# Output projection taken tile by tile from two weight pieces, with the second norm of the first tile issued beside the second tile

### What is the reference?

```python
def trunk_layer(x, mod, states, p, pos):
    sh1, sc1, g1, sh2, sc2, g2 = jnp.split(mod[:, None, :].astype(x.dtype), 6, axis=-1)
    h = rmsnorm(x, p['norm1_g']) * (1.0 + sc1) + sh1
    mix, new_states = mixer(h, states, p, pos)      # ends in concatenate([y_ret, y_ssd, y_lru]) @ p['w_out']
    x = x + g1 * mix
    h = rmsnorm(x, p['norm2_g']) * (1.0 + sc2) + sh2
    x = x + g2 * conv_ffn(h, p)
    return x, new_states

def conv_ffn(h, p):
    u = dwconv(h @ p['ffn_w_up'], p['ffn_conv_w'], p['ffn_conv_b'])    # width 3 along the tokens
    val, gate = jnp.split(u, 2, axis=-1)
    return (jax.nn.silu(gate) * val) @ p['ffn_w_down']
```

### Which lines change?

The projection's weights come as two pieces of 512 columns in place of eight of 128. Its blocks are ordered tile by tile, so the first tile's sum of squares is complete after 8 of 16 blocks; in group 0 the first tile's root, multiplies and scaling are issued between the adds and squares of the second tile's blocks 11 to 14. The halo is written per feature chunk, behind the multiply two chunks on, and the first unit of the up-projection waits per chunk in place of for all. The upper slots open from the first up-projection piece in place of the third projection piece. Arithmetic is unchanged.

```diff
-    for fc in range(8):
-        pl.append((("out", fc), "w_out", fc * 128, 128, D))
+    for i in range(2):
+        pl.append((("out", i), "w_out", i * 512, 512, D))
...
-                order += [(l, g, ("out", fc)) for fc in range(8)]
+                order += [(l, g, ("out", i)) for i in range(2)]
...
-            wide = place[l, 0, ("out", 2)] <= i < (place[1, 0, ("q",)] if l == 0 else len(order))
+            wide = place[l, 0, ("upv", 0)] <= i < (place[1, 0, ("q",)] if l == 0 else len(order))
...
-        def pe_square(q, e, l, g, i, ntb, sq):
+        def pe_square(q, e, l, g, i, sq):
             q.wait_ge(*at("act_sq2", l, g, i))
-            e.matmul(out=ps[6 + i % ntb], lhsT=onesb[:], rhs=sq[:, i % 8, :], start=(i // ntb == 0), stop=(i // ntb == 7)).then_inc(*tick("pe_sumsq2", l, g, i))
+            e.matmul(out=ps[6 + i // 8], lhsT=onesb[:], rhs=sq[:, i % 8, :], start=(i % 8 == 0), stop=(i % 8 == 7)).then_inc(*tick("pe_sumsq2", l, g, i))
...
-                for fc in range(8):
-                    wv, wi = pe_piece(q, l, g, ("out", fc))
-                    for tb in range(ntb):
-                        i = fc * ntb + tb
-                        if i >= 5:
-                            q.wait_ge(*at("dve_res1", l, g, i - 5))
-                        for kc in range(8):
-                            ins = e.matmul(out=ps[1 + i % 5][:, :], lhsT=wv[:, kc, :], rhs=B.ycT[:, kc, tb * 512:(tb + 1) * 512], start=(kc == 0), stop=(kc == 7))
-                        ins.then_inc(*tick("pe_out", l, g, i))
-                        if i >= 3:
-                            pe_square(q, e, l, g, i - 3, ntb, B.n2[0])
-                    M.note("pe_out", "piece", wi)
+                wvs = [pe_piece(q, l, g, ("out", i)) for i in range(2)]
+                for i in range(8 * ntb):
+                    tb, fc = divmod(i, 8)
+                    wv, wi = wvs[fc // 4]
+                    if i >= 5:
+                        q.wait_ge(*at("dve_res1", l, g, i - 5))
+                    for kc in range(8):
+                        ins = e.matmul(out=ps[1 + i % 5][:, :], lhsT=wv[:, kc, fc % 4 * 128:(fc % 4 + 1) * 128], rhs=B.ycT[:, kc, tb * 512:(tb + 1) * 512], start=(kc == 0), stop=(kc == 7))
+                    ins.then_inc(*tick("pe_out", l, g, i))
+                    if i in (8 * ntb - 5, 8 * ntb - 1):
+                        M.note("pe_out", "piece", wi)
+                    if i >= 3:
+                        pe_square(q, e, l, g, i - 3, B.n2[0])
                 for i in range(8 * ntb - 3, 8 * ntb):
-                    pe_square(q, e, l, g, i, ntb, B.n2[0])
-                q.wait_ge(*at("dve_halo2", l, g))
+                    pe_square(q, e, l, g, i, B.n2[0])
...
+                                    if u == 0:
+                                        q.wait_ge(*at("dve_halo2", l, g, kc))
...
-            for i in range(8 * ntb):
-                fc, tb = divmod(i, ntb)
+
+            def squared(i):
+                tb, fc = divmod(i, 8)
                 t0 = (seg0 + 2 * tb) * SEGT
                 q.wait_ge(*at("dve_res1", l, g, i))
                 if i >= 8:
                     q.wait_ge(*at("pe_sumsq2", l, g, i - 8))
                 e.activation(out=sq[:, i % 8, :], in_=xT[:, fc, t0:t0 + 512], func=AF.Square).then_inc(*tick("act_sq2", l, g, i))
-            for tb in range(ntb):
-                q.wait_ge(*at("pe_sumsq2", l, g, 7 * ntb + tb))
+
+            def root(tb):
+                q.wait_ge(*at("pe_sumsq2", l, g, 8 * tb + 7))
                 e.activation(out=rstd[:, tb, :], in_=ps[6 + tb], func=AF.Ln, scale=1.0 / D, bias=epsT[:]).then_inc(*tick("act_lnms", l, g, 2, tb))
-            for tb in range(ntb):
                 q.wait_ge(*at("act_lnms", l, g, 2, tb))
                 e.activation(out=rstd[:, tb, :], in_=rstd[:, tb, :], func=AF.Exp, scale=-0.5).then_inc(*tick("act_rstd", l, g, 2, tb))
-            for tb in range(ntb):
-                for kc in range(8):
-                    q.wait_ge(*at("dve_tmpx", l, g, 2, tb, kc))
-                    e.activation(out=B.h2T[:, kc, 2 * tb:2 * tb + 2, 1:257], in_=tmpx[:, kc % 4, :].rearrange("p (a b) -> p a b", a=2), func=AF.Identity, scale=A2[:, l, kc, g:g + 1], bias=modT[:, l, 24 + kc, g:g + 1]).then_inc(*tick("act_h", l, g, 2, tb, kc))
+
+            def scaled(tb, kc):
+                q.wait_ge(*at("dve_tmpx", l, g, 2, tb, kc))
+                e.activation(out=B.h2T[:, kc, 2 * tb:2 * tb + 2, 1:257], in_=tmpx[:, kc % 4, :].rearrange("p (a b) -> p a b", a=2), func=AF.Identity, scale=A2[:, l, kc, g:g + 1], bias=modT[:, l, 24 + kc, g:g + 1]).then_inc(*tick("act_h", l, g, 2, tb, kc))
+
+            for i in range(8):
+                squared(i)
+            if ntb == 2:
+                for i in range(8, 11):
+                    squared(i)
+                root(0)
+                for i in range(11, 15):
+                    squared(i)
+                    scaled(0, 2 * i - 22)
+                    scaled(0, 2 * i - 21)
+                squared(15)
+            root(ntb - 1)
+            for kc in range(8):
+                scaled(ntb - 1, kc)
...
+        def dve_out(q, e, l, g, B, seg0, nseg):
+
+            ntb = nseg // 2
+            _, rstd, tmpx = B.n2
+            for edge in (0, 257):
+                e.memset(ap=B.h2T[:, :, 0 if edge == 0 else nseg - 1, edge:edge + 1], constant=0.0)
+
+            def scale(tb, kc):
+                t0 = (seg0 + 2 * tb) * SEGT
+                q.wait_ge(*at("act_rstd", l, g, 2, tb))
+                if kc >= 4 or tb > 0:
+                    q.wait_ge(*at("act_h", l, g, 2, *((tb, kc - 4) if kc >= 4 else (tb - 1, kc + 4))))
+                e.tensor_tensor(out=tmpx[:, kc % 4, :], in0=xT[:, kc, t0:t0 + 512], in1=rstd[:, tb, :], op=ALU.mult).then_inc(*tick("dve_tmpx", l, g, 2, tb, kc))
+
+            def halo(kc):
+
+                h, lk = B.h2T, flags[:, seg0 + 1:seg0 + nseg]
+                q.wait_ge(*at("act_h", l, g, 2, ntb - 1, kc))
+                e.tensor_tensor(out=h[:, kc, 1:nseg, 0], in0=h[:, kc, 0:nseg - 1, 256], in1=lk, op=ALU.mult)
+                e.tensor_tensor(out=h[:, kc, 0:nseg - 1, 257], in0=h[:, kc, 1:nseg, 1], in1=lk, op=ALU.mult).then_inc(*tick("dve_halo2", l, g, kc))
+
+            for i in range(8 * ntb):
+                tb, fc = divmod(i, 8)
+                q.wait_ge(*at("pe_out", l, g, i))
+                ts_ = slice((seg0 + 2 * tb) * SEGT, (seg0 + 2 * tb + 2) * SEGT)
+                e.scalar_tensor_tensor(out=xT[:, fc, ts_], in0=ps[1 + i % 5][:, :], scalar=modT[:, l, 16 + fc, g:g + 1], in1=xT[:, fc, ts_], op0=ALU.mult, op1=ALU.add).then_inc(*tick("dve_res1", l, g, i))
+                if 11 <= i < 15:
+                    scale(0, 2 * i - 22)
+                    scale(0, 2 * i - 21)
+            for kc in range(8):
+                scale(ntb - 1, kc)
+                if kc >= 2:
+                    halo(kc - 2)
+            halo(6)
+            halo(7)
+
...
-                dve_residual(q, e, l, g, seg0, ntb, "pe_out", "dve_res1", lambda i: ps[1 + i % 5], 16)
-                for edge in (0, 257):
-                    e.memset(ap=B.h2T[:, :, 0 if edge == 0 else nseg - 1, edge:edge + 1], constant=0.0)
-                dve_norm(q, e, (l, g, 2), B.n2, ntb, seg0)
-                dve_halo(q, e, B.h2T, l, g, seg0, nseg, 1, "dve_halo2", at("act_h", l, g, 2, ntb - 1, 7))
+                dve_out(q, e, l, g, B, seg0, nseg)
```

### What does the profiler show before the change?

How to read it: one execution, slowest core, us unless ns; L and a number is a source line. 1 busy time by engine, 2 the same in 40 slices (tenths; PEclk the granted TensorE clock), 3 DMA queues, 4 the chain that set the end, 5 groups by cost and what they waited for, 6 DMA issues and landing times.

```text
span 2126.8 us, 30380 instructions; the slowest of 8 cores (2109.1 to 2126.8 us)
## 1 busy us (share of the span) xinstructions
PE 1468.6 (69%) x10338; PEld 957.5 (45%) x10338; DVE 1234.4 (58%) x1902; ACT 902.3 (42%) x1518; POOL 383.1 (18%) x410
## 2 busy tenths in 40 slices
PE   0186744669999765469857684466999967656993
PEld 0054432328884343237624453232888424423850
DVE  0277377748992223657737757774899213564943
ACT  1433573445550244445334357344555024734513
POOL 2142006510000120320012400551000002050000
PEclk9988876889999886579978897688999988867996
DMA  9447201093335292039644520109233532106753
GB/s 212 86 84 133 43 6 38 1 139 51 61 56 90 50 152 45 16 60 158 115 85 75 95 50 6 38 1 139 50 61 55 85 65 53 16 15 107 138 98 119
DMA packets 48806, 156.54 MB, mean 74 GB/s; under 512 B 13712, under 2 KB 21776, under 8 KB 39440
## 3 DMA queue, kind: packets, MB, share of 16 engines
q0 software_dynamic: 27072, 130.65, 37.5%
q1 hardware_dynamic: 21584, 23.96, 3.5%
HBM read 271.83 MB, written 13.39 MB: 134 GB/s over the span
## 4 chain that ended last, share of the span: by engine, by line
PE 38%; DVE 22%; issue 16%; ACT 8%; POOL 6%; POOLq 5%; DMA 4%; DVEq 1%; ACTq 0%; SPq 0%; PEldq 0%
PE psd L797 11%; DVE uacc L1485 9%; POOLq L384 5%; PE psd L683 5%; PE psd L764 4%; DVE actT L1475 4%; PE psd L502 4%; POOL X L1545 3%; PE psd L648 2%; DMA wbuf<-wpk 2%; PE psd L530 2%; DVE tmpx L1128 2%; PE psd L593 1%; POOL Vss L1539 1%; PE psd L600 1%
## 5 line engine op out<-in xcount | busy, mean ns | idle before, releaser
L782 PE MATMUL psd<-h2T,wbuf 128*128 128x258 bf16 x4224 | 480.7, 275 | 46.7 <-DVE h2T L1259 46.7
L782 PEld LDWEIGHTS psd<-h2T,wbuf 128*128 128x128 bf16 x4224 | 410.1, 98 | 117.4 <-issue 55.4
L374 POOL DMA_DIRECT2D wbuf<-wpk x168 | 89.6, 539 | 1316.0 <-PE psd L782 512.7
L797 PE MATMUL psd<-actT,wbuf 128*128 128x512 bf16 x1056 | 237.4, 389 | 20.4 <-DVE uacc L1487 20.4
L1428 DVE SCALAR_TENSOR_TENSOR xT<-psd,modT,xT 128x512 f32<-128x512 f32 x96 | 72.0, 751 | 286.3 <-PE psd L797 199.8
L1487 DVE SCALAR_TENSOR_TENSOR uacc<-psd,pk,uacc 128x512 f32<-128x512 f32 x264 | 198.0, 750 | 28.5 <-DVE uacc L1485 1.4
L1113 ACT ACTIVATE uacc<-psd,pk 128x512 f32<-128x512 f32 x264 | 194.9, 767 | 42.3 <-PE psd L782 42.0
L1485 DVE SCALAR_TENSOR_TENSOR uacc<-psd,pk,uacc 128x512 f32<-128x512 f32 x264 | 196.0, 742 | 25.4 <-ACT uacc L1113 25.3
L797 PEld LDWEIGHTS psd<-actT,wbuf 128*128 128x128 bf16 x1056 | 105.5, 100 | 151.5 <-issue 32.9
L1101 ACT ACTIVATE uacc<-uacc 128x512 f32<-128x512 f32 x132 | 83.2, 630 | 192.6 <-DVE uacc L1487 192.6
L683 PE MATMUL psd<-X,cmat 128*128 128x384 f32 x192 | 101.6, 694 | 52.9 <-POOL X L1545 52.9
(11 more groups left out here) (202 smaller groups left out, 2160.1 us busy)
## 6 DMA issues: line engine op xcount, KB each, us to landing
wbuf<-wpk POOLq DMA_DIRECT2D x72, 1024.0 KB, 14.1
wbuf<-wpk POOLq DMA_DIRECT2D x32, 704.0 KB, 7.8
wbuf<-wpk POOLq DMA_DIRECT2D x24, 768.0 KB, 7.1
wbuf<-wpk POOLq DMA_DIRECT2D x32, 256.0 KB, 5.0
yT<-yo SPq DMA_DIRECT2D x24, 256.0 KB, 2.1
o_ssd<-Sst SPq DMA_DIRECT2D x24, 192.0 KB, 2.0
xT<-xT SPq DMA_DIRECT2D x8, 512.0 KB, 18.7
wbuf<-wpk POOLq DMA_DIRECT2D x8, 512.0 KB, 7.6
```

The costliest lines, as they stand in the source:

```text
L782: ins = e.matmul(out=pair(pd[u % 4])[:, s2, 0:258], lhsT=wv[:, kc, j * 128:(j + 1) * 128], rhs=B.h2T[:, kc, 2 * p + s2, :], start=(kc == 0 ...
L797: ins = e.matmul(out=ps[i % 7][:, :], lhsT=wv[:, kc, :], rhs=B.actT[:, kc, tb * 512:(tb + 1) * 512], start=(kc == 0), stop=(kc == 21))
```

### How long did it take before?

| what | before |
|---|---|
| time, median of 3 runs | 2133.45 us (2132.54 to 2135.83) |
| the profiled execution's own time | 2128.32 us, span 2126.8 us |
| busy TensorE / VectorE / ScalarE / GpSimd | 1468.6 / 1234.4 / 902.3 / 383.1 us |
| TensorE's idle time ahead of the up-projection (L782), released by the halo (L1259) | 46.7 us |
| add of a projection block to xT (L1428), mean of one | 751 ns |
| square of a block (L830), as the timeline shows each | 0.63 us |
| tmpx multiply (L1128) / h2T activation (L840), one | 684 / 802 ns |
| VectorE's three operations of an up-projection block (L1485, L1487, L1475), mean of one | 742, 750, 680 ns |
| one projection block in the timeline: 8 matmuls (L764) and a square matmul (L735) | a new block each 1.94 us |

### What happened to the run time?

Change in run time: -0.56%.

The changed kernel took 2123.52 us in the median, 2133.45 before, 9.9 us less. The ratios in this document leave out the runs in which the cores of one die had a lower clock, here two of the five after and one of the five before; the ratio is 0.9944 with the interval [0.9921, 0.9967], or some 12 us less (7 to 17). The profiled execution took 2117.86 us, its span was 2116.3 (2126.8 before).

What follows compares the result with a forecast made beforehand. Between projection and up-projection TensorE waits for a ScalarE and VectorE chain, and VectorE paces the feed-forward. Two layers of 5.5 (group 0) plus 2 us (group 1) gain 15, less 3 for the clock: 2122 us, range 2114 to 2130.

Steps and rivals of the forecast that it cites:

- the last term: Weight pieces, all stages: they hold the same phase of the slots and are issued earlier, so nothing was counted.
- The lag of the interleaved work: Group 0, first tile's work beside the second tile's blocks: put at 2 us, leaving 5.5 of 7.5 us gain.
- The halos: Norm ahead of the up-projection: a halo pair costs VectorE an estimated 0.3 to 0.4 us per chunk.
- The eight chunks with their halos: Behind the root: one tile's eight chunks take 8 to 8.5 us, 9 us to the first up-projection block.
- The hidden first unit: Up-projection start: the 3.5 us of its 16 matmuls at the low clock hide beside the chunks.
- its price: Second unit may stay at the low clock, giving back up to 1.7 us in four places; half taken, 3 us.
- an earlier start passes through to the stage's end: Last projection block to up-projection: nothing overlaps and VectorE paces the feed-forward, so start shifts reach the end; no separate size.

### Why the prediction of the time held and its sum did not

**The outcome.** The kernel became 9.9 us faster (2133.45 to 2123.52 us in the medians, some 12 us by the ratio; 2122 was predicted) because it gained 18.9 us between the output projection and the down-projection and lost 9.7 us at one barrier, where GpSimd's drain waits for weight pieces that had become four times as large. The predicted gain of 12 us came close by luck: two errors of opposite sign took each other's place.

**The step that failed** was the last term: weight pieces keep the phase of their slots and are issued earlier, so nothing was counted for them. The phase was kept. But in layer 0, group 1 the two pieces are issued just ahead of GpSimd's drain at the end of the retention stage, 1024 KB each in place of 256, behind other pieces that were still on their way. The pieces land one behind the other: at 256 KB the two landed 1.6 and 1.2 us behind the piece before them (806.0, 807.7, 808.9 us), at 1024 KB 6.1 and 5.5 us (801.9, 808.0, 813.5), 8.7 us more together. The drain ended at 809.4 us before and 814.0 after, 0.5 us behind the landing of the last piece each time, although it began 5 us earlier; TensorE's wait for it grew from 14.4 to 24.3 us and the stretch from 31.3 to 41.1. With the two pieces alone in the old kernel the stretch was 39.9 us and the time 0.34% above the old one. With the drain put ahead of those issues, and the same pieces in the same order, it was 19.8 us and the time 1.75% below, although the last piece then landed at 814.9 us, 22 us after TensorE had gone on. It is thus the drain that makes the pieces' landing everybody's wait. The cost could have been read from the trace before: the chain there already held 15.85 us of that drain, in a stage that the diff doesn't touch. At the other three retention barriers the stretches moved by 0.4 us at most: in layer 1, group 1 the drain grew from 4.8 to 10.6 us on one core, and the stage still ended with VectorE's work.

In the Trainium skill, the page Perfetto Trace Analysis, section "DMA Instruction — SWDGE (GPSIMD)", says that such an issue ends in the profile when its descriptors are written, not when the data has moved. The trace agrees: the issue is 0.53 us long and the data landed 25.1 us after it, so an issue that looks done says nothing of a drain behind it.

**The lag of the interleaved work was mis-sized.** The first tile's work between the adds and squares of the second was put at 2 us of delay for the second root. From the end of the last block to the first multiply it was 4.14 us (462.55 to 466.69), 3.56 before: a lag of 0.6, 1.4 us less than was put in and 2.8 over the two layers. Each block's work on VectorE and ScalarE fitted almost into TensorE's 1.94 us. With the first tile's work put back behind the last block, each group 0 took 5.9 us longer.

**The halos were mis-sized.** They were estimated at 0.3 to 0.4 us a chunk. From one multiply to the next with a halo pair between were 0.75 us (468.64 to 469.39); the first three, with none between, took 1.90 us, a step of 0.60: 0.15 us a chunk, and the multiply too is a little under the 0.64 put in. The eight chunks with their halos took 6.9 us (466.69 to 473.57), where 8 to 8.5 had been forecast, and the first up-projection block came 8.0 us behind the first multiply in layer 0, group 0 and 7.7 in the other three places, where 9 had been forecast: 4.9 us in all.

**The hidden first unit was right, and so was its price.** The first unit's 3.5 us at the low clock now run beside the multiplies. With the unit made to wait for all chunks again, the four stretches grew by 9.2 us together. The price is the low clock in the second unit. From the first block to the second, by the medians of the cores, were 2.1 and 2.5 us in the groups 0 (1.8 before) and 3.4 and 3.3 in the groups 1 (2.2 and 2.3 before): 3.3 us given back over both layers, where 3 had been put in. That an earlier start passes through to the stage's end held as well: in layer 0, group 0 the first block came 8.0 us earlier behind the last projection block, and the stretch to the down-projection is 7.0 us shorter.

**Sum.** Forecast 15 less 3, nothing for pieces: 12. Measured 18.9 less 9.7, and 0.5 us of other differences (3.0 lost in the SSD scan, 2.5 gained elsewhere): 8.7 in the medians of the cores, 9.9 in the times. Of the 6.9 us between 12 and 18.9 the lag and the chunks make 2.8 and 4.9, less 0.3 for the clock: 7.4, half a microsecond more than was measured. Not explained: the second half of the SSD scan in layer 1, group 0 rose from 69.2 to 72.2 us; its cores stood between 66.5 and 72.6 before and between 71.6 and 73.5 after, with the two pieces alone the median was 72.2 too, and in the other four runs, which all have the two pieces, 71.7 to 72.7. That points to the pieces, but there is one trace alone without them, and no run isolates it.

### What carries over to other kernels?

When a change makes transfers larger or moves their issue, look at every barrier between issue and use, above all at a drain on the engine that issues them, and not only at whether the data comes in time. Report the end of a stage before the prefetches for the next are issued: that one move, on top of this change, took the kernel from 0.9944 to 0.9825 of the old time. The same wait still stands in layer 0, group 0, where TensorE waits 16.8 us for that drain in the old kernel and 16.9 in the changed one (profiled cores); the drain wasn't moved there, so what that would give is open. And a sum per stage is worth making even if the total agrees with the forecast, since here the total hid two errors of 7 and 10 us.

### What did the hardware show that was not expected?

GpSimd's drain lasted until the weight transfers that GpSimd had issued had landed: it ended 0.5 us behind the last landing in the old and in the changed kernel (808.9 and 809.4; 813.5 and 814.0), and 0.2 us behind it where it was moved (768.2 and 768.4). It is no coincidence of one place: after the setup each core has 13 drains of GpSimd behind transfers of its own that were still on their way, and in both kernels all 104 of them ended behind the last landing, by 0.2 to 1.3 us. A pair of halo writes on VectorE, 0.17 us each by their rows, lengthened the step from one multiply to the next by only 0.15 us. And the same sparse first unit, TensorE busy for 2.9 of 3.7 us in both groups, was followed on the profiled core by a rise of the clock within the second unit in group 0 but only after it in group 1; the cores differ in this, since in layer 1, group 1 the two blocks stood 2.2 us apart on one of them and 3.15 to 3.44 on the others.
